# Expert weights split into lead and rest over all four row blocks, and one small transfer moved behind the weights

### What does this kernel compute?

```python
def moe(h, w_router, b_router, w_gate, b_gate, w_up, b_up, w_down, b_down):
    t = h.reshape(-1, d)
    logits = (t @ w_router + b_router).astype(jnp.float32)
    top_val, top_idx = lax.top_k(logits, TOP_K)          # 4 of 32
    weights = jax.nn.softmax(top_val, axis=-1)
    ...
    g = lax.ragged_dot(xs, w_gate, sizes) + b_gate[e_sorted]
    u = lax.ragged_dot(xs, w_up, sizes) + b_up[e_sorted]
    g = jnp.minimum(g, SWIGLU_LIMIT)
    u = jnp.clip(u, -SWIGLU_LIMIT, SWIGLU_LIMIT)
    a = (u + 1.0) * (g * jax.nn.sigmoid(SWIGLU_ALPHA * g))
    ys = lax.ragged_dot(a, w_down, sizes) + b_down[e_sorted]
```

### Which lines change?

All four row blocks are split, and the four-byte matmuls of the first list are gone: a half of a unit has 12 split matmuls in place of 9 and one four-byte one. The leads, rests, and the lead and rest of the tokens (`xl`, `xr`, `al`, `ar`) have four blocks. To make room in the on-chip memory, `a_rows` has one buffer instead of two, `a2f` shares the place of `x2f`, `y_rows2` that of `g_sb`, and the lists of item numbers are cut to their length. The transfer that brings an item's expert number to every partition, which was issued first in an item, is issued ahead of the down weights of unit 4, behind the gate and up weights; the wait for `sel_ready` moves with it.

```diff
-        SPLIT, SLOTS = KH - 1, 4
-        SN = SPLIT * HALF
+        SLOTS = 4
+        SN = KH * HALF
...
-        (al, ar), af = (sb(n, [P, 2, SPLIT, P], F32R) for n in ("al", "ar")), sb("af", [P, 2, P])
-        x2f, a2f = (sb(n, [P, KC, NT2]) for n in ("x2f", "a2f"))
-        a_rows = sb("a_rows", [P, 2, HALF])
+        al, ar = (sb(n, [P, 2, KH, P], F32R) for n in ("al", "ar"))
+        x2f = sb("x2f", [P, KC, NT2])
+        a2f = x2f
+        a_rows = sb("a_rows", [P, HALF])
...
                 e = expert_of(w)
-                if not first:
-                    sp.wait_ge(sel_ready, w)
-                with nc.allow_non_contiguous_dma(reason="one number to every partition"):
-                    sp.dma_start(e_all[:, :], S["items"][0:1, bass.ds(w, 1)].broadcast_to([P, 1])).then_inc(ea_in, 16)
                 for u in range(6):
+                    if u == (0 if first else 4):
+                        if not first:
+                            sp.wait_ge(sel_ready, w)
+                        with nc.allow_non_contiguous_dma(reason="one number to every partition"):
+                            sp.dma_start(e_all[:, :], S["items"][0:1, bass.ds(w, 1)].broadcast_to([P, 1])).then_inc(ea_in, 16)
...
-                    nc.scalar.copy(lead[h % SLOTS], raw(u, t, slice(0, SPLIT))).then_inc(lead_done, 1)
+                    nc.scalar.copy(lead[h % SLOTS], raw(u, t, slice(0, KH))).then_inc(lead_done, 1)
...
-                nc.scalar.copy(al[:, h], psb[2 * h][:, 0:SPLIT * P].rearrange("p (k n) -> p k n", n=P))
-                nc.scalar.copy(af[:, h, :], psb[2 * h][:, SPLIT * P:KH * P]).then_inc(af_done, 1)
+                nc.scalar.copy(al[:, h], psb[2 * h][:, :].rearrange("p (k n) -> p k n", n=P)).then_inc(al_done, 1)
...
-                    v.tensor_tensor(rest[h % SLOTS], raw(u, t, slice(0, SPLIT)), lead[h % SLOTS].bitcast(F32), ALU.subtract).then_inc(rest_done, 1)
+                    v.tensor_tensor(rest[h % SLOTS], raw(u, t, slice(0, KH)), lead[h % SLOTS].bitcast(F32), ALU.subtract).then_inc(rest_done, 1)
...
-            def unit(w, u, whole, l, r_, first_k, to, before=False):
-
-
-                for t in range(2):
-                    pe.wait_ge(w_in[u][t], 16 * (w + 1))
-                for t in range(2):
-                    last = mm(to[t], whole, raw(u, t, slice(SPLIT, KH)).rearrange("p k n -> p (k n)"), start=first_k, stop=False)
-                    if before and t == 0:
-                        last.then_inc(unit_free, 1)
+            def unit(w, u, l, r_, first_k, to, before=False):
+
+
                 for t in range(2):
                     h = 2 * u + t
                     pe.wait_ge(rest_done, 12 * w + h + 1)
-                    for k in range(SPLIT):
-                        mm(to[t], l[:, k, :], lead[h % SLOTS][:, k, :], start=False, stop=False)
+                    for k in range(KH):
+                        last = mm(to[t], l[:, k, :], lead[h % SLOTS][:, k, :], start=first_k and k == 0, stop=False)
+                        if before and t == 0 and k == 0:
+                            last.then_inc(unit_free, 1)
                         mm(to[t], r_[:, k, :], lead[h % SLOTS][:, k, :], start=False, stop=False)
                         last = mm(to[t], l[:, k, :], rest[h % SLOTS][:, k, :], start=False, stop=False)
                     last.then_inc(half_free, 1)
```

More of the change, by code:

```diff
@@ L1305, in experts @@
         w_d = sb("w_d", [P, KC, D])
-        with nc.sbuf_tensor("d_leads", [P, SLOTS, SPLIT, HALF], F32R) as leads:
+        with nc.sbuf_tensor("d_leads", [P, SLOTS, KH, HALF], F32R) as leads:
             pass
-        space = sb("space", [P, 6, D])
-        rests_own = sb("rests", [P, 2, SPLIT, HALF], F32R)
+        space = sb("space", [P, 8, D])
+        rests_own = sb("rests", [P, 2, KH, HALF], F32R)
         rest_view = rest_y.rearrange("p a b -> p (a b)")[:, 0:2 * SN].rearrange("p (s k n) -> p s k n", s=2, n=HALF)
@@ L1313, in experts @@
         x_rows, x_rows2 = sb("x_rows", [P, D]), sb("x_rows2", [NT2, D])
-        (xl, xr), xf = (sb(n, [P, 2, SPLIT, P], F32R) for n in ("xl", "xr")), sb("xf", [P, 2, P])
-        (al, ar), af = (sb(n, [P, 2, SPLIT, P], F32R) for n in ("al", "ar")), sb("af", [P, 2, P])
-        x2f, a2f = (sb(n, [P, KC, NT2]) for n in ("x2f", "a2f"))
-        a_rows = sb("a_rows", [P, 2, HALF])
+        xl, xr = (sb(n, [P, 2, KH, P], F32R) for n in ("xl", "xr"))
+        al, ar = (sb(n, [P, 2, KH, P], F32R) for n in ("al", "ar"))
+        x2f = sb("x2f", [P, KC, NT2])
+        a2f = x2f
+        a_rows = sb("a_rows", [P, HALF])
         gsu = sb("gsu", [P, 3, HALF])
         g_sb, s_sb, u_sb = (gsu[:, n, :] for n in range(3))
-        y_rows, y_rows2 = sb("y_rows", [P, D]), sb("y_rows2", [P, QW])
+        y_rows, y_rows2 = sb("y_rows", [P, D]), g_sb[:, 0:QW]
         bias_gu, bias_d = sb("bias_gu", [P, D], F32R), sb("bias_d", [P, D], F32R)
@@ L1326, in experts @@
         at2, at2_u = sb("at2", [P, 1]), sb("at2_u", [P, 1], U32)
-        ids_sb, e_all, e_f = sb("ids_sb", [1, P], I32), sb("e_all", [P, 1], I32), sb("e_f", [P, 1])
+        ids_sb, e_all, e_f = sb("ids_sb", [1, ITEMS + 2], I32), sb("e_all", [P, 1], I32), sb("e_f", [P, 1])
         PK = PLE // P
@@ L1331, in experts @@
         bias_raw = space[:, 2 * PK:2 * PK + 2, :]
-        pT = a_rows[:, :, 0:PLE].rearrange("p s (k n) -> p s k n", n=P)
+        pT = a_rows[:, :].rearrange("p (s k n) -> p s k n", s=2, n=P)
         ple_out = (y_rows[:, :], gsu[:, 0:2, :].rearrange("p a n -> p (a n)"))
@@ L1358, in experts @@
             sem(n) for n in ("gu_ready", "g_done", "gu_read", "s_done", "over_done", "a_done", "limits_set"))
-        at_ready, af_done, ar_done, xt_ready, xf_done, xr_done = (
-            sem(n) for n in ("at_ready", "af_done", "ar_done", "xt_ready", "xf_done", "xr_done"))
+        at_ready, al_done, ar_done, xt_ready, xl_done, xr_done = (
+            sem(n) for n in ("at_ready", "al_done", "ar_done", "xt_ready", "xl_done", "xr_done"))
         y_ready, y_done = sem("y_ready"), sem("y_done")
@@ L1425, in _ @@
             sp.wait_ge(item_out, 16)
-            sp.dma_start(ids_sb[:, :], S["items"][0:1, :]).then_inc(item_back, 16)
-            sp.dma_start(class_sb[:, :], S["items"][1:2, :]).then_inc(item_back, 16)
+            sp.dma_start(ids_sb[:, :], S["items"][0:1, 0:ITEMS + 2]).then_inc(item_back, 16)
+            sp.dma_start(class_sb[:, :], S["items"][1:2, 0:ITEMS + 2]).then_inc(item_back, 16)
             sp.wait_ge(item_back, 32)
@@ L1480, in _ @@
             nc.gpsimd.memset(x_rows2[:, :], 0.0).then_inc(rows_clear, 1)
-            nc.gpsimd.memset(y_rows2[:, :], 0.0).then_inc(rows_clear, 1)
-            pool.wait_ge(rows_clear, 3)
+            pool.wait_ge(rows_clear, 2)
             pool.wait_ge(slots_done, 1)
@@ L1511, in turned_rows @@
                     act.wait_ge(xt_ready, 2 * w + n + 1)
-                    nc.scalar.copy(xl[:, n], psb[2 * n + 1][:, 0:SPLIT * P].rearrange("p (k n) -> p k n", n=P))
-                    nc.scalar.copy(xf[:, n, :], psb[2 * n + 1][:, SPLIT * P:KH * P]).then_inc(xf_done, 1)
+                    nc.scalar.copy(xl[:, n], psb[2 * n + 1][:, :].rearrange("p (k n) -> p k n", n=P)).then_inc(xl_done, 1)
             def sigmoid(w, first, h):
@@ L1629, in make_rests @@
                     dve.wait_ge(lead_done, 12 * w + h + 1)
-                    v.tensor_tensor(rest[h % SLOTS], raw(u, t, slice(0, SPLIT)), lead[h % SLOTS].bitcast(F32), ALU.subtract).then_inc(rest_done, 1)
+                    v.tensor_tensor(rest[h % SLOTS], raw(u, t, slice(0, KH)), lead[h % SLOTS].bitcast(F32), ALU.subtract).then_inc(rest_done, 1)
             def rest_rows(w):
                 for n in range(2):
-                    dve.wait_ge(xf_done, 2 * w + n + 1)
-                    v.tensor_tensor(xr[:, n], psb[2 * n + 1][:, 0:SPLIT * P].rearrange("p (k n) -> p k n", n=P), xl[:, n].bitcast(F32),
+                    dve.wait_ge(xl_done, 2 * w + n + 1)
+                    v.tensor_tensor(xr[:, n], psb[2 * n + 1][:, :].rearrange("p (k n) -> p k n", n=P), xl[:, n].bitcast(F32),
                                     ALU.subtract).then_inc(xr_done, 1)
             def rest_a(w, h):
-                dve.wait_ge(af_done, 2 * w + h + 1)
-                v.tensor_tensor(ar[:, h], psb[2 * h][:, 0:SPLIT * P].rearrange("p (k n) -> p k n", n=P), al[:, h].bitcast(F32),
+                dve.wait_ge(al_done, 2 * w + h + 1)
+                v.tensor_tensor(ar[:, h], psb[2 * h][:, :].rearrange("p (k n) -> p k n", n=P), al[:, h].bitcast(F32),
                                 ALU.subtract).then_inc(ar_done, 1)
@@ L1682, in gated @@
                 dve.wait_ge(g_done, n + 1)
-                if not first:
-                    dve.wait_ge(at_ready, n - 1)
-                v.scalar_tensor_tensor(a_rows[:, h, :], u_sb, 1.0, g_sb, ALU.add, ALU.mult).then_inc(a_done, 1)
+                if h or not first:
+                    dve.wait_ge(at_ready, n)
```

(17 more changed lines are left out.)

### Where does the old version spend its time?

How to read it: one execution, slowest core, us unless ns; L and a number is a source line. 1 busy time by engine, 2 the same in 40 slices (tenths; PEclk the granted TensorE clock), 3 DMA queues, 4 the chain that set the end, 5 groups by cost and what they waited for, 6 DMA issues and landing times. The chain is left out here.

```text
span 3053.0 us, 37760 instructions
## 1 busy us (share of the span) xinstructions
PE 2729.5 (89%) x12424; PEld 1764.7 (58%) x12425; DVE 1917.4 (63%) x3197; ACT 1156.1 (38%) x1501; POOL 482.4 (16%) x503
## 2 busy tenths in 40 slices
PE   2887999999999996698999999999999999999968
PEld 1464544444476475365666666666666656666656
DVE  3753589999578656364665656565555655666636
ACT  3201431111234211354554545455454544555522
POOL 0000025010000200411111211112121111121210
PEclk9958999999999897899999999999999999999989
DMA  3353001011100533777787979678787777998742
GB/s 94 49 77 94 28 28 45 31 54 64 55 1 1 162 112 107 234 275 264 266 313 253 330 247 353 239 273 301 275 298 272 269 246 262 322 336 298 244 146 90
DMA packets 277365, 565.60 MB, mean 185 GB/s; under 512 B 48962, under 2 KB 64836, under 8 KB 277284
## 3 DMA queue, kind: packets, MB, share of 16 engines
q1 hardware_dynamic: 239908, 515.50, 48.0%
q0 software_dynamic: 23760, 41.54, 5.8%
q10 hardware_dynamic: 13616, 7.50, 1.0%
HBM read 518.51 MB, written 52.12 MB: 187 GB/s over the span
## 5 line engine op out<-in xcount | busy, mean ns | idle before, releaser
L1507 ACT CAST d_leads<-ring 128x1536 fp32r<-128x1536 f32 x272 | 400.9, 1479 | 512.0 <-PE banks L1837 512.0
L1630 DVE TENSOR_TENSOR rest_y<-ring,d_leads 128x1536 fp32r<-128x1536 f32 x136 | 239.0, 1758 | 286.8 <-ACT d_leads L1507 286.8
L1835 PE MATMUL banks<-d_leads,d_xl 128*128 128x512 f32 x816 | 376.3, 461 | 0.0
L1630 DVE TENSOR_TENSOR d_rests<-ring,d_leads 128x1536 fp32r<-128x1536 f32 x136 | 236.1, 1756 | 206.7 <-ACT d_leads L1507 206.7
L1836 PE MATMUL banks<-d_leads,d_xr 128*128 128x512 f32 x816 | 318.5, 390 | 0.0
L1507 ACT CAST d_leads<-d_w_d 128x1536 fp32r<-128x1536 f32 x136 | 201.3, 1480 | 193.2 <-PE banks L1837 193.2
L1828 PE MATMUL banks<-ring,d_xf 128*128 128x512 f32 x544 | 265.6, 611 | 3.8 <-issue 3.8
L1828 PE MATMUL banks<-d_w_d,d_af 128*128 128x512 f32 x272 | 151.5, 684 | 98.0 <-issue 98.0
L923 PE MATMUL banks<-hT,b_wring 128*128 128x512 f32 x512 | 222.3, 592 | 0.0
L1835 PE MATMUL banks<-d_leads,d_al 128*128 128x512 f32 x408 | 203.3, 498 | 0.0
L1836 PEld LDWEIGHTS banks<-d_leads,d_xr 128*128 128x128 f32 x816 | 154.0, 189 | 62.1 <-issue 33.2
(11 more groups left out here) (412 smaller groups left out, 4814.2 us busy)
## 6 DMA issues: line engine op xcount, KB each, us to landing
ring<-w_gate SPq DMA_DIRECT2D x136, 1024.0 KB, 7.4
ring<-w_up SPq DMA_DIRECT2D x136, 1024.0 KB, 9.3
d_w_d<-w_down SPq DMA_DIRECT2D x136, 1024.0 KB, 8.3
b_wring<-w_in SPq DMA_DIRECT2D x7, 2048.0 KB, 7.8
a_x_all<-x SPq DMA_DIRECT2D x8, 512.0 KB, 11.3
s_mix_s<-b_buf SPq DMA_DIRECT2D x16, 256.0 KB, 2.0
s_gate_a<-b_buf SPq DMA_DIRECT2D x16, 256.0 KB, 2.0
c_gate<-s_gate_a SPq DMA_DIRECT2D x16, 256.0 KB, 3.0
```

The costliest lines, as they stand in the source:

```text
L1507: nc.scalar.copy(lead[h % SLOTS], raw(u, t, slice(0, SPLIT))).then_inc(lead_done, 1)
L1630: v.tensor_tensor(rest[h % SLOTS], raw(u, t, slice(0, SPLIT)), lead[h % SLOTS].bitcast(F32), ALU.subtract).then_inc(rest_done, 1)
L1835: mm(to[t], l[:, k, :], lead[h % SLOTS][:, k, :], start=False, stop=False)
```

### How fast was the old version?

| what | value |
|---|---|
| time, median of 3 runs | 3043.37 us (3042.97 to 3052.18) |
| time of the profiled execution | 3054.94 us |
| its span | 3053.0 us, granted clock 0.944 |
| PE busy | 2729.5 us (89%) |
| DVE busy | 1917.4 us (63%) |
| ACT busy | 1156.1 us (38%) |
| expert loop, roughly | 1280 to 2915 us of the span |
| leads of gate and up weights (L1507) | x272, 1479 ns each |
| rests of gate and up weights (L1630) | x136 and x136, 1758 and 1756 ns each |
| four-byte matmuls of gate and up (L1828) | x544, 611 ns each |
| matmuls of a second list, gate and up (L1844) | x1536, 382 ns each |
| core's memory traffic from 2600 to 2800 us | 324 GB/s, DMA engines 0.93 busy |

### What was predicted before the run?

TensorE was taken to set the pace, twice an item meeting or awaiting ScalarE and VectorE work done in turn. Longer waits less TensorE's savings gave 42 + 5 us: 3043 + 47 = 3090 us, range 3045 to 3122.

### Faster or slower?

The edit cost 2.2% of the run time.

The changed kernel takes 3118.93 us (3116.02 to 3121.54) against 3047.77 us before: a ratio of 1.022, 95% interval 1.0187 to 1.0253: slower beyond the noise, by about 2%. The profiled execution has a span of 3114.7 us against 3053.0.

The account below looks back on a forecast made before the run.

Parts of the forecast that it names:

- +47 us on 3043: Whole loop: 42 us from the 22 items without a second list, 5 us from the 12 with one.
- A unit saves 0.39 us on TensorE, 80 us over the loop: TensorE, each unit: two four-byte matmuls (about 1.75 us) become six split ones (1.36), over six units and 34 items.
- A lead and a rest in a row grow by 1.07 us together: ScalarE and VectorE: with four row blocks, lead 1.47 to 1.96 us, rest 1.72 to 2.29, roughly in proportion.
- The gating had no slack against the first turning of a: After unit 1, no second list: +1.07 us lies on the path, and TensorE's 0.39 of unit 2 is lost.
- Before unit 5 the chain of lead, rest, gating, two rests of the next item and the rest of `a` grows by 2.4 us: Wait before unit 5: +1.07 us from lead, rest, gating, then +1.3 from next item's two rests and rest of a.
- the sum had 3.05: Items without second list, to start of unit 5: 1.07 - 0.39 + 1.07 + 1.3 = +3.05 us.
- The moved transfer matters to nothing TensorE waits for: Head of the queue: first weights start earlier, no TensorE wait hangs on it; the number has most of an item to land.
- The strongest way to the other side: Only the second chain lengthens, or growth is below proportion: TensorE's 80 us outweigh some 50, near 3015 us; faster 0.14.
- the first chain: After unit 1: last lead, last rest, gating, turning of a; +1.07 us without a second list, otherwise hidden by its matmuls.

### Why was the prediction right in its direction and too low in its size?

The main cause of the measured outcome: the change makes TensorE's own work shorter, but adds a fourth row block to every lead (ScalarE, 1479 to 1910 ns) and every rest (VectorE, 1758 to 2291 ns), and TensorE waits for a row of these at fixed points of each item. With TensorE's instructions, buffers and transfers of the change kept, but leads and rests of the weights of three blocks (the third used twice, so that part of the product is left out), the kernel took 3027.77 us in place of 3118.93; the loop was 88 us shorter. Most of it sits at one point, unit 5, whose lead and rest of `a` stand behind the next item's first leads and rests: with only that order turned round in both kernels, so that lead and rest of `a` are made first, the change no longer cost anything (2909.87 us with it, 2925.31 without, where 3118.93 stood against 3047.77).

The forecast was 3090 us (3045 to 3122), as +47 us on 3043. Measured were 3118.93 us against 3047.77: the medians differ by 71 us, the two profiled spans by 62, 60 of them in the loop (the profiled execution before, 3054.94 us, was longer than its median). An item is one expert with its list of tokens, six units of weights; the last unit, unit 5, needs lead and rest of the second half of the turned `a`. Step by step:

- *A unit saves 0.39 us on TensorE, 80 us over the loop.* Nearly, a little too high. Where nothing else acts, the stretch with unit 3 fell from 6.31 to 5.97 us and unit 5 at full clock from 5.92 to 5.57: 0.35 us, and all stretches that became shorter give 68 us. What the Trainium skill states in "FP8 and Floating Point Precision", section "TensorE Precision Notes", is that true FP32 takes four passes through the array. The trace agrees: the two four-byte matmuls of a unit cost 1.75 us, 0.87 each, where a split one of the same size costs 0.23, so 3.8 times as much.
- *A lead and a rest in a row grow by 1.07 us together.* Mis-sized a little: 0.43 + 0.53 = 0.96. The Trainium skill, "VectorE: DVE Perf Modes", section "The TRN2 errata — SBUF-src ops pay a fixed extra latency per instruction", gives an fp32 `tensor_tensor` add over N elements as (N + 151) / 0.96 ns, so the fixed part does not grow; the trace agrees, 2291 ns for 2048 elements and 1758 for 1536.
- *The gating had no slack against the first turning of a, so the growth shows there in items without a second list.* Right: the stretch went from 6.30 to 7.16 us, +0.86 where +1.07 was said, with 1.1 us of new idle time ahead of the turning; in items with a second list it shows nothing.
- *Before unit 5 the chain of lead, rest, gating, two rests of the next item and the rest of `a` grows by 2.4 us, of which TensorE's savings are to be taken.* Right in kind and close in size: from the first bias to unit 5 an item without a second list grew by 2.76 us (0.86 - 0.34 + 0.18 + 0.05 + 2.01) where the sum had 3.05; with a second list by 1.74 (-0.38 - 0.36 - 0.38 + 2.86 = 1.74) where it had 1.6.
- *Left out of the sum: the clock.* This is the step that missed. The sum priced the idle time ahead of unit 5 alone, and unit 5 as if its speed stayed what it was. But with that wait comes a granted clock of 1.2 GHz in part of unit 5: in 20 of 34 items before, in 33 of 34 after. Its time above full clock rose from 35 to 64 us over 33 items, +29 us, about half of the whole loss. The page of before already had a sign of it, in the mean of the down units' four-byte matmuls (684 ns, against 611 ns for those of gate and up).
- The two errors had opposite signs. Taking the 29 us of the low clock off, the loop is 31 us longer, 16 less than forecast. Of these about 7 are an event of the profiled execution before: in one item TensorE sat idle 4.7 us ahead of turning the rows of a second list, and the stretch took 23.63 us in place of 16.97; the profiled execution after has no such item. Some 10 more are the items without a second list: 2.76 us to the start of unit 5 where the sum had 3.05, and 1.00 us given back by units 0 and 1 where it had 0.78. So it is in part luck that the time fell inside the range, 3 us below its end: the forecast's own +47 with the 29 us of the clock would make about 3124 us on 3047.77.
- *The moved transfer matters to nothing TensorE waits for.* Right: alone it gave 3042.73 us against 3044.39, ratio 0.9994 (0.9978 to 1.001).
- *The strongest way to the other side: the first chain does not show, and TensorE's 80 us outweigh the rest.* It did not come, since the chain before unit 5 alone lengthened that stretch by 76 us, more than the 68 us saved. But it was the right rival: once unit 5's chain is out of the way, with the 34 us of waits ahead of the turnings of `a` still there, the change stops costing.

Not settled: the share of the low clock by itself. It always came with the longer wait, and no run kept the wait and took the clock away.

### What carries over to other kernels?

When work is moved from the engine with the highest busy share to others, price the points at which it waits for them, not their busy shares: here VectorE was 63% busy, and still TensorE waited 2.9 us an item for it ahead of unit 5 and had 0.08 us to spare ahead of the first turning of `a` in the item read. In an engine's program order, look for large work for the next round that stands ahead of a small operation that the fast engine needs now; turning that order round was worth 4% here, and decided whether the change cost anything. A wait of some microseconds on TensorE is to be priced with the clock that follows it.

### What did the runs show of the hardware?

Between the kernels, the low clock in unit 5 becomes more frequent as TensorE's idle time ahead of unit 5 grows. Over the 34 items of each trace (idle time ahead of unit 5 on average, items whose unit 5 ran in part at 1.2 GHz):

| kernel | idle time | items |
|---|---|---|
| lead and rest of `a` made ahead of the next item's, without and with the change | 0.4 and 0.6 us (at most 0.8) | 0 and 0 |
| before | 2.9 us | 20 |
| the change with leads and rests of three blocks | 3.6 us | 32 |
| after | 5.2 us | 33 |

The last item of the loop, behind which no next item's rests are made, waits 0.5 us before and 0.7 after, and kept the full clock in both. But the length alone does not decide: in the kernel before, 20 waits of 2.7 to 3.1 us were followed by the low clock and 13 of the same length were not. What else decides is not shown.

At 1.2 GHz split matmuls of 512 columns stand 0.427 us apart, at 2.4 GHz 0.227. In the kernel before, the drop began in 17 of the 20 items only after unit 5's first matmul, 0.3 to 1.4 us after it; in the kernel after it began in 31 of the 33 in the idle time already. Here is one of the former, as busy time by stretch (stretch, its length; busy time and number of instructions of PE, PEld, DVE, ACT and POOL; granted clock, DMA share, GB/s). The idle time is granted 1.00, and the first 4.3 us of unit 5 0.66 on average:

```profile
2769.30:2772.30 3.00, 0.00 (x0) 0.03 (x1) 3.00 (x4) 1.81 (x7) 0.00 (x0) 1.00 1.05 387
2772.30:2776.60 4.30, 4.29 (x9) 2.63 (x10) 0.83 (x2) 0.00 (x0) 0.00 (x0) 0.66 1.04 408
...
2777.20:2779.80 2.60, 2.60 (x13) 2.14 (x12) 0.30 (x1) 1.48 (x1) 0.00 (x0) 1.00 0.31 123
```

The Trainium skill, "TensorE: Matmul & The Clock Gate", section "What's actually happening", has the same two levels, 1.2 GHz after idle time and 2.4 GHz once TensorE has been busy; the traces agree on both.

At the turn of its loop VectorE has an idle piece that its input does not explain. In 21 items of each trace it goes straight from the gating of one item to the first rests of the next, and sits idle 1.34 to 1.40 us in between, in the kernel before and after alike. In one item of the kernel after, the gating ended at 2076.37, the first of the two leads (1.91 us from 2074.69) was made at 2076.60, and the rests began at 2077.76: 1.16 us in which the lead was ready. Over the 21 items this is 1.1 to 1.2 us after and 0.8 us before. The piece lies in the chain ahead of unit 5; what fills it is not shown.
